# New step orders, two-part first weights, a narrower layer norm and 15 matmuls of a constant tile in an eight-core hybrid decoder trunk

### Which function is being tuned?

```python
def trunk(x, c, bufs_a, bufs_b, hs, reset_first, ...):
    sc = jax.nn.silu(c)
    mod = (jnp.einsum('bd,de->be', sc, w_ada[l]) + b_ada[l])[:, None, :]
    sh_m, sc_m, gt_m, sh_f, sc_f, gt_f = jnp.split(mod, 6, axis=-1)
    h = rms_norm(x, g_mix[l]) * (1 + sc_m) + sh_m
    u = jnp.einsum('btd,de->bte', h, w_in[l]) + b_in[l]
    u_val, u_glu, u_rec, u_y = jnp.split(u, [W_A, 2 * W_A, 2 * W_A + W_B], axis=-1)
    ga = u_val * jax.nn.sigmoid(u_glu)
    ca, nba = causal_dwconv(ga, bufs_a[l], conv_a_w[l], conv_a_b[l])          # width 31, 512 channels
    ya = jax.nn.silu(layer_norm(ca, ln_a_g[l], ln_a_b[l]))
    cb, nbb = causal_dwconv(u_rec, bufs_b[l], conv_b_w[l], conv_b_b[l])       # width 4, 512 channels
    hb, hlast = rg_lru(cb, hs, w_gate_a[l], b_gate_a[l], w_gate_x[l], b_gate_x[l], lru_lambda[l], reset_first)
    yb = hb * jax.nn.gelu(u_y)
    mix = jnp.einsum('bte,ed->btd', jnp.concatenate([ya, yb], axis=-1), w_out[l])
    x = x + gt_m * mix
    h2 = rms_norm(x, g_ffn[l]) * (1 + sc_f) + sh_f
    ff = jnp.square(jax.nn.relu(jnp.einsum('btd,df->btf', h2, w_up[l])))
    x = x + gt_f * jnp.einsum('btf,fd->btd', ff, w_down[l])
    return rms_norm(x, g_final), tails and last states
```

### Which lines change?

The orders of STEPS and STRIPS and of the instructions of TensorE, ScalarE and VectorE in the middle stage are new, and the 16 later modulation steps stand elsewhere. The parameters are split in two transfers, the first two k-blocks of the first recurrent weights are a transfer of their own ahead of the rest, and in the first stage the `rec_m` of the preceding tile may go ahead of `ada_m` (LAG). The layer norm's subtraction, square, variance and scaling are done on the 136 tokens of the core (`xc`) instead of 166, `decay` waits for the first gate alone, and each of the four silu tiles raises `ya_done` by itself. TensorE gets 15 matmuls of `ones_d` by itself (`warm`), whose results nobody reads.

```diff
@@ -61,27 +61,16 @@
...
-ADA_GAP = (2, 1, 1, 1, 2, 1, 1, 1, 1, 1, 1, 1, 1, 1)
 MOD, WMM = "w_ada", "w_mm"
-def mods(gap):
-    first = KD + sum(ADA_GAP[0:gap])
-    return range(first, first + ADA_GAP[gap])
 STEPS = [(MOD, i) for i in range(KD)] + [(WMM, P_REC), (WMM, P_REC + 1)]
-STEPS += [(WMM, n) for n in range(4)] + [(MOD, s) for s in mods(0)]
-STEPS += [(WMM, P_REC + 2)] + [(MOD, s) for s in mods(1)] + [(WMM, P_REC + 2)] + [(MOD, s) for s in mods(2)]
-STEPS += [(WMM, P_REC + 2)] + [(MOD, s) for s in mods(3)] + [(WMM, P_REC + 3)] + [(MOD, s) for s in mods(4)]
-STEPS += [(WMM, P_REC + 3)] + [(MOD, s) for s in mods(5)] + [(WMM, P_REC + 3)]
-for _n in range(4):
-    STEPS += [(WMM, 4 + _n)] + [(MOD, s) for s in mods(6 + _n)]
-for _n in range(J):
-    STEPS += [(WMM, P_Y + _n)] + [(MOD, s) for s in mods(10 + _n)]
+STEPS += [(MOD, KD + 0), (MOD, KD + 1), (MOD, KD + 2), (WMM, 0), (WMM, 1), (WMM, 2), (WMM, 3), (WMM, P_REC + 2),
+          (WMM, P_REC + 2), (WMM, 4), (WMM, 5), (WMM, P_REC + 2), (WMM, P_REC + 3), (WMM, 6), (WMM, P_REC + 3),
+          (WMM, 7), (WMM, P_REC + 3), (MOD, KD + 3), (WMM, P_Y + 0), (MOD, KD + 4), (WMM, P_Y + 1), (MOD, KD + 5),
+          (MOD, KD + 6), (MOD, KD + 7), (MOD, KD + 8), (MOD, KD + 9), (MOD, KD + 10), (MOD, KD + 11), (WMM, P_Y + 2),
+          (MOD, KD + 12), (MOD, KD + 13), (MOD, KD + 14), (WMM, P_Y + 3), (MOD, KD + 15)]
 STEPS += [(WMM, n) for n in range(P_OUT, PIECES)]
@@ -96,9 +85,10 @@
-STRIPS = [("rec", 0, i) for i in range(NC)] + [("rec", 1, 0)] + [("a", n) for n in range(4)]
-STRIPS += [("rec", 2, i) for i in range(NC)] + [("rec", 3, i) for i in range(NC)]
-STRIPS += [("a", 4), ("turn", 1)] + [("a", n) for n in range(5, N_A)] + [("y", j) for j in range(J)]
+STRIPS = [("rec", 0, i) for i in range(NC)] + [("rec", 1, 0)]
+STRIPS += [("a", 0), ("a", 1), ("a", 2), ("a", 3), ("rec", 2, 0), ("rec", 2, 1), ("a", 4), ("a", 5), ("rec", 2, 2),
+           ("rec", 3, 0), ("a", 6), ("rec", 3, 1), ("a", 7), ("rec", 3, 2), ("y", 0), ("y", 1), ("turn", 1),
+           ("y", 2), ("y", 3)]
 STRIPS += [("out", d) for d in range(KD)] + [("none",)]
@@ -115,12 +105,14 @@
...
 N_PAR = 0
-for _name, _n in (("b_in", 16), ("b_ada", 48), ("g_mix", 8), ("g_ffn", 8), ("g_final", 8), ("cab", J), ("lng", J),
-                  ("lnb", J), ("cbb", J), ("bga", J), ("bgx", J), ("lam", J), ("cbw", KB * J), ("caw", KA * J),
+for _name, _n in (("b_ada", 48), ("g_mix", 8), ("pick_m", 2), ("lam", J), ("bga", J), ("bgx", J), ("b_in", 16),
+                  ("g_ffn", 8), ("g_final", 8), ("cab", J), ("lng", J),
+                  ("lnb", J), ("cbb", J), ("cbw", KB * J), ("caw", KA * J),
                   ("h0", J), ("st_a", J * HALO), ("st_b", J * (KB - 1)), ("keep", RESETS), ("reset", RESETS),
-                  ("pick", 2 * GROUPS), ("pick_m", 2)):
+                  ("pick", 2 * GROUPS)):
     PAR[_name] = N_PAR
     N_PAR += _n
+PAR_FIRST = PAR["b_in"]
@@ -139,6 +131,16 @@
...
 SQ = 3
+W_FIRST = 2
+W_REST = 2
+LAG = (0, 0, 0, 1, 2, 2, 2, 2)
+LAMBDA = 4
@@ -191,8 +193,9 @@
...
         tb = sb("tb", [P, J, 2, KB - 1])
-        sq_a = sb("sq_a", [P, J, OWN_A])
-        rstd = sb("rstd", [P, OWN_A])
+        xc = sb("xc", [P, J, MY])
+        sq_a = sb("sq_a", [P, J, MY])
+        rstd = sb("rstd", [P, MY])
         mx = sb("mx", [P, KD, MY])
@@ -208,10 +211,10 @@
...
-        par_in, c_in, wg_in, xo_in = sem("par_in"), sem("c_in"), sem("wg_in"), sem("xo_in")
+        par_first, par_in, c_in, wg_in, xo_in = sem("par_first"), sem("par_in"), sem("c_in"), sem("wg_in"), sem("xo_in")
         x_in = [sem(f"x_in{i}") for i in range(KD)]
         raw_in = [sem(f"raw_in{i}") for i in range(SLOTS)]
-        stored = sem("stored")
+        stored, w_first = sem("stored"), sem("w_first")
         act_ord, dve_ord, pool_ord = sem("act_ord"), sem("dve_ord"), sem("pool_ord")
@@ -315,13 +318,19 @@
...
             sp_.dma_start(c_in_t[:, :, :], c2).then_inc(c_in, 16)
+            sp_.dma_start(par[:, 0:PAR_FIRST], par_d[:, 0:PAR_FIRST]).then_inc(par_first, 16)
             load(0)
-            sp_.dma_start(par[:, :], par_d).then_inc(par_in, 16)
             tile(0)
-            load(1)
+            at = slice(0, W_FIRST * P)
+            sp_.dma_start(raw[:, 2 * SLOT_OF[1][0]:2 * SLOT_OF[1][0] + 2, at], w_mm[LOADS[1][1], :, :, at]).then_inc(w_first, 16)
             for i in range(1, KD):
...
                 load(i + 1)
+                if i == W_REST:
+                    at = slice(W_FIRST * P, D)
+                    sp_.dma_start(raw[:, 2 * SLOT_OF[1][0]:2 * SLOT_OF[1][0] + 2, at],
+                                  w_mm[LOADS[1][1], :, :, at]).then_inc(raw_in[SLOT_OF[1][0]], 16)
+            sp_.dma_start(par[:, PAR_FIRST:N_PAR], par_d[:, PAR_FIRST:N_PAR]).then_inc(par_in, 16)
             load(KD + 1)
@@ -399,20 +408,25 @@
...
+            def row_of(k):
+                act.wait_ge(mm_done, MOD_DONE[k])
+                if k >= 2:
+                    act.wait_ge(turn_m_mm, k - 1)
+                act.activation(row_m[:, k % 2, :], ps[:, ADA_BANK, 0:PAIR], ACT.Copy).then_inc(row_m_out, 1)
+            row_of(0)
             for k in range(KD):
...
                 act.activation(sq[:, at, :], h_full[:, k, 0:TOK], ACT.Square).then_inc(sq_done, 1)
-                act.wait_ge(mm_done, MOD_DONE[k])
-                if k >= 2:
-                    act.wait_ge(turn_m_mm, k - 1)
-                act.activation(row_m[:, k % 2, :], ps[:, ADA_BANK, 0:PAIR], ACT.Copy).then_inc(row_m_out, 1)
-                if k == 1:
+                if k > 0:
+                    row_of(k)
+                if k == LAMBDA - 1:
                     own(act.activation(sp[:, 0, :], col("lam", 0, J), ACT.Abs))
                     act.activation(sp[:, 1, :], sp[:, 0, :], ACT.Exp, scale=-1.0).then_inc(k_a, 1)
-                if k == 2:
+                if k == LAMBDA:
                     act.wait_ge(k_d, 1)
@@ -458,46 +472,51 @@
...
                 mj, aj = m[:, j % 2, :], a[:, j % 2, :]
-                act.wait_ge(th_done, 2 * j + (1 if j in (2, 3) else 2))
+                act.wait_ge(th_done, 2 * j + 1)
                 act.activation(aj, mj, ACT.Exp, scale=k4[:, 1, j:j + 1], bias=k4[:, 1, j:j + 1]).then_inc(a_done, 1)
...
+            def gelu(j):
+                act.wait_ge(mm_done, w_done(P_Y + j))
+                act.activation(gel[:, j, :], ps[:, bank(("y", j)), 0:MY], ACT.Gelu_apprx_tanh,
+                               bias=col("b_in", 3 * J + j)).then_inc(gelu_done, 1)
+            act.wait_ge(k_d, 2)
             rec_bias(0)
             rec_bias(1)
-            act.wait_ge(k_d, 2)
             sigmoid(0)
             sigmoid(1)
-            for j in range(2):
-                gate_out(j, 0)
-                gate_out(j, 1)
-                decay(j)
+            gate_out(0, 0)
+            decay(0)
+            gate_out(0, 1)
+            gate_out(1, 0)
+            decay(1)
+            sigmoid(2)
             rec_bias(2)
+            gate_out(1, 1)
+            sigmoid(3)
+            rec_bias(3)
             gate_out(2, 0)
+            gelu(0)
+            gate_out(2, 1)
             decay(2)
-            gate_out(2, 1)
             row(1)
-            rec_bias(3)
-            sigmoid(2)
-            sigmoid(3)
             gate_out(3, 0)
...
             gate_out(3, 1)
-            for j in range(J):
-                act.wait_ge(mm_done, w_done(P_Y + j))
-                act.activation(gel[:, j, :], ps[:, bank(("y", j)), 0:MY], ACT.Gelu_apprx_tanh,
-                               bias=col("b_in", 3 * J + j)).then_inc(gelu_done, 1)
+            gelu(1)
+            gelu(2)
+            gelu(3)
             row(2)
...
             act.wait_ge(ln_mm, 2)
-            root(rstd[:, :], ps[:, VAR_BANK, 0:OWN_A], rsa_done)
+            root(rstd[:, :], ps[:, VAR_BANK, 0:MY], rsa_done)
             act.activation(spare[:, 1:2], eps[:, :], ACT.Silu)
...
             for j in range(J):
-                for dst, src in ((slice(0, OWN), slice(0, OWN)), (slice(OWN, MY), slice(GA_S, OWN_A))):
-                    last = act.activation(mx[:, j, dst], conv_a[:, j, src], ACT.Silu, scale=col("lng", j), bias=col("lnb", j))
-            last.then_inc(ya_done, 1)
+                act.activation(mx[:, j, :], xc[:, j, :], ACT.Silu, scale=col("lng", j), bias=col("lnb", j)).then_inc(ya_done, 1)
             act.activation(spare[:, 2:3], eps[:, :], ACT.Ln)
@@ -558,16 +577,17 @@
...
-            dve.wait_ge(par_in, 16)
+            dve.wait_ge(par_first, 16)
             own(dve.tensor_scalar(b_scale[:, :], col("b_ada", KD, KD), 1.0, None, ALU.add))
             scaled(0)
-            summed(1)
-            scaled(1)
+            for i in range(1, LAMBDA):
+                summed(i)
+                scaled(i)
             e_, u_, ln_, w_ = (sp[:, n, :] for n in (1, 2, 3, 4))
...
             dve.tensor_scalar(u_, e_, 1.0, None, ALU.add).then_inc(k_d, 1)
-            summed(2)
-            scaled(2)
+            summed(LAMBDA)
+            scaled(LAMBDA)
```

(230 more changed lines are left out.)

### What does the profiler show before the change?

One profiled execution on the slowest core, in us unless ns is written; L12 is line 12 of the kernel. 1 busy time (PEld: TensorE's weight loads), 2 busy tenths in 40 slices (PEclk: granted clock), 3 DMA queues, 4 the chain that ended last, 5 costly groups with the idle time before them and its releaser, 6 DMA issues.

```text
span 344.2 us, 5406 instructions; the slowest of 8 cores (340.8 to 344.2 us)
## 1 busy us (share of the span) xinstructions
PE 288.2 (84%) x1942; PEld 234.0 (68%) x1942; DVE 138.0 (40%) x370; ACT 92.9 (27%) x148; POOL 9.5 (3%) x32
## 2 busy tenths in 40 slices
PE   0269999899699399939940769999999999999993
PEld 0135655686354157726640669999999999999993
DVE  0115644668759939185299314441111100100002
ACT  1241233756561183302920251211001000000001
POOL 2000000000000200000030000000000000000000
PEclk9999999999899699987975769999999999999999
DMA  6999999999975705897991008778879978710001
GB/s 190 308 343 327 339 331 320 319 319 328 345 251 194 238 7 169 309 300 242 308 335 50 0 2 273 239 256 292 289 263 305 296 252 303 275 33 2 0 2 66
DMA packets 15017, 77.61 MB, mean 225 GB/s; under 512 B 3856, under 2 KB 5008, under 8 KB 6288
## 3 DMA queue, kind: packets, MB, share of 16 engines
q1 hardware_dynamic: 14992, 77.27, 68.0%
HBM read 76.57 MB, written 0.70 MB: 225 GB/s over the span
## 4 chain that ended last, share of the span: by engine, by line
PE 70%; DVE 10%; ACT 9%; issue 5%; DMA 4%; SPq 1%; DVEq 0%; ACTq 0%
PE ps L878 46%; PE ps L885 8%; PE ps L901 5%; DMA raw<-w_ada 4%; PE ps L853 3%; PE ps L826 2%; DVE conv_a L635 2%; PE ps L990 2%; DVE cb L653 2%; DVE m L694 1%; PE ps L1012 1%; ACT gx L456 1%; PE ps L835 1%; DVE gx L691 1%; ACT mx L499 1%
## 5 line engine op out<-in xcount | busy, mean ns | idle before, releaser
L878 PE MATMUL ps<-ff,raw 128*128 128x136 f32 x512 | 60.3, 279 | 0.0
L878 PEld LDWEIGHTS ps<-ff,raw 128*128 128x128 f32 x512 | 59.8, 190 | 0.0
L878 PE MATMUL ps<-h,raw 128*128 128x136 f32 x448 | 52.3, 279 | 0.6 <-DVE h L786 0.6
L878 PEld LDWEIGHTS ps<-h,raw 128*128 128x128 f32 x448 | 52.0, 190 | 0.7 <-issue 0.7
L635 DVE SCALAR_TENSOR_TENSOR conv_a<-ga,par,conv_a 128x166 f32<-128x166 f32 x120 | 38.9, 390 | 0.0
L878 PEld LDWEIGHTS ps<-h_a,raw 128*128 128x128 f32 x192 | 27.8, 201 | 11.7 <-issue 11.1
L754 DVE SCALAR_TENSOR_TENSOR x_own<-ps,mod,x_own 128x128 f32<-128x128 f32 (+1 forms) x32 | 7.8, 284 | 68.0 <-PE ps L878 59.6
L878 PE MATMUL ps<-h_a,raw 128*128 128x166 f32 (+1 forms) x192 | 29.4, 311 | 6.3 <-DVE mod L603 5.3
L885 PE MATMUL ps<-h_full,raw 128*128 128x344 f32 (+1 forms) x96 | 33.3, 486 | 0.0
L878 PE MATMUL ps<-h_full,raw 128*128 128x344 f32 (+1 forms) x96 | 29.3, 457 | 0.0
L878 PEld LDWEIGHTS ps<-h_full,raw 128*128 128x128 f32 x96 | 18.3, 194 | 12.2 <-issue 3.5
(11 more groups left out here) (128 smaller groups left out, 260.6 us busy)
## 6 DMA issues: line engine op xcount, KB each, us to landing
raw<-w_mm SPq DMA_DIRECT2D x44, 1024.0 KB, 6.5
raw<-w_ada SPq DMA_DIRECT2D x24, 1024.0 KB, 17.0
h_full<-xt SPq DMA_DIRECT2D x8, 516.0 KB, 21.5
x_own<-xt SPq DMA_DIRECT2D x1, 544.0 KB, 21.1
y<-h SPq DMA_DIRECT2D x2, 272.0 KB, 2.1
par<-par_d SPq DMA_DIRECT2D x1, 209.0 KB, 6.7
wg<-wga SPq DMA_DIRECT2D x2, 64.0 KB, 23.6
wg<-wgx SPq DMA_DIRECT2D x2, 64.0 KB, 18.5
```

The source lines that it names most:

```text
L878: last = mm(ps[:, bank(name), 0:width], piece_at(n)[:, k * P:(k + 1) * P], operand(k0 + k), start=(k0 + at == 0), stop=(k0 + at == of - 1))
```

### How long did it take before?

| what | before |
|---|---|
| time, median of 3 | 345.67 us (345.55 to 345.9) |
| the profiled execution's own time | 345.86 us |
| its span (slowest core; all cores 340.8 to 344.2) | 344.2 us |
| granted TensorE clock, mean of the core shown | 0.939 |
| PE / PEld / DVE / ACT busy over the span | 288.2 / 234.0 / 138.0 / 92.9 us |
| PE busy from 60 to 200 us | 108.1 us of 140 |
| DVE busy from 60 to 200 us | 92.5 us of 140 |
| DMA | 77.61 MB, 225 GB/s over the span, 308 GB/s over the first 75 us |

### What happened to the run time?

The kernel now needs 9.5% less time.

The changed kernel takes 313.0 us (median of 4 runs, 311.76 to 313.64) against 345.78 us before (345.55 to 346.15): ratio 0.9046, 95% interval 0.9017 to 0.9076, or 32.8 us less. The forecast of 310 us and its range hold, but one of the terms under it came out with the wrong sign. In the experiments some executions had cores at a lower mean clock than the others; those times are left out, and where one or none is left the spans of the undisturbed cores stand beside it.

What follows compares the result with a forecast made beforehand. First stage held by loads, middle stage by VectorE, which idles and does taps late, last stage by TensorE's own matmuls. 345.7 less 6 (first), 29 (middle) and 1 (last) gave about 310 us, range 299 to 323.

Steps and rivals of the forecast that it cites:

- VectorE sets the middle stage, and taps belong in its gaps: Middle stage: VectorE is the bottleneck, works 92.5 of 140 us, idles early and does taps late; taps total 38.9 us.
- Both engines have about 91 us side by side: Middle stage: new places of evictions, gates and taps give VectorE and TensorE about 91 us of work each, in parallel.
- The middle stage, 29 us: Middle stage up to the output projection's start: 29 us gained beyond the first stage's 6, projection starting at 166 us.
- the 1 us for the projection: Last stage: perhaps 1 us less at a low clock in the 6.79 us of the output projection's start.
- The walk through the new order with the old durations: Middle stage: walked with the durations of before, taps end near 152 us and the projection starts near 160.
- the 6 us that I added for waits that a walk misses: Middle stage: 6 us added to the walk's 160 us for missed waits, so the projection starts at 166.
- The first stage, 6 us earlier: First stage, ending at 61.75 us before: fewer weights ahead of loads and TensorE's earlier start end it about 6 us earlier.
- The 15 extra matmuls: First stage: they fall where TensorE idles, so they were priced at nothing.
- The layer norm, about 2 us: End of middle stage: narrower layer norm and silu tile by tile take about 2 of the 29 us.
- The strongest way to the other side: Middle stage: four groups' conv_b, gate, decay, recur chain stays serial, VectorE stalls at recur, 348 us; slower overall given 0.03.

### Why the total was right, and which step of it failed

**The main cause.** The kernel is 32.8 us faster because the new orders of the middle stage let VectorE and TensorE work side by side: from 66.3 to 160 us, 93.7 us, VectorE is now busy for 89.0 us and TensorE for 87.8. From the end of the first stage to the last matmul on the layer norm's result a core needs a median of 107.05 us where it needed 145.1, 38 us less, while VectorE's busy sum over the span stays at 137.6 us (138.0 before). Its waits for the scan's decay (14.0 us), the GLU's sigmoid (11.2 us) and strips (8.8 us) are gone, 34.0 us in all. Two runs bound this. With the first stage of before and the new middle stage the kernel took 308.93 us, so nothing of the gain needs the first stage. With the new first stage and the old middle stage it took 351.5 us, so nothing of it comes without the middle stage and its narrower layer norm.

**VectorE sets the middle stage, and taps belong in its gaps: right.** The prediction read from the trace that VectorE idles early and catches up with taps at the end. With 41 of the taps moved back to the end the kernel took 325.7 us, 12.7 us more, and 41 times 0.31 us is 12.7 us; by the stage's length alone it is 13.3 us more.

**Both engines have about 91 us side by side: right (89.0 and 87.8 us), and tighter than I took it.** After the result I held that VectorE alone set the pace and that strips had room. With five modulation steps of 1.0 us put back ahead of strips the kernel took 316.9 us, 3.9 more, and core spans rose by 5.2 us at the median. So the modulation steps' late place is part of the cause: what VectorE does not need soon stands behind what it does. How much of the 38 us each of the other moves brought was not taken apart; beside the taps' 13 us, these 4 and some 2.5 of the layer norm that leaves some 18 us for the orders of strips, gates, evictions and ScalarE's work together.

The granted clock has a part in this that was not taken apart either. For nearly the same number of matmul instructions (538 and 539) from the first stage's end to the projection's take-up, TensorE was busy for 106.3 us before and for 96.3 us now; its mean granted clock there was 0.87 and is 0.98. What this is worth by itself no run shows.

**The middle stage, 29 us: mis-sized.** With the 1 us for the projection the forecast was 30 us for what measured 38. The walk through the new order with the old durations gave 104 us from the first stage's end (about 56) to the projection's start (160); measured on the slowest core it is 103.3 (66.3 to 169.63). The walk came out within a microsecond; the 6 us that I added for waits that a walk misses were not there.

**The first stage, 6 us earlier: failed, with the wrong sign.** The prediction argued that fewer bytes ahead of the second modulation load and an earlier start of TensorE would end the stage at 55.75 us. It ends at 66.3 us on the slowest core, 65.8 at the median, 4.9 later than before. With the first stage of before put back the kernel gained 4.1 us. Three things were overlooked:

- For tiles 1 to 3 the new order does the recurrent matmuls first. TensorE does start early (16.31 us), but then modulation step, row copy, turn and scaling of the next tile follow one another in the open. Between the end of tile 1's modulation step at 22.73 us and the next recurrent matmul at 25.59 us TensorE does 0.59 us of the chain's work. The idle time also brought the half clock: the next twelve recurrent matmuls took 5.41 us on seven of the eight cores, and twelve take 3.71 us at the full clock. The old order covers all that with the same matmuls and runs at 5.13 us per tile. With the modulation step first in all tiles the kernel took 310.8 us, and the stage ended 2.6 us earlier, so this is about half of the loss.
- One square sum moved behind 1.85 us of matmuls, and the root that ScalarE takes of it came into the chain. With that order and all transfers of before the stage still ended at 63.0 us, against 61.2 with the old order as well; the two chains of waits show 1.6 us at this place. No run moved this sum alone.
- The smaller transfers brought nothing. By the bytes ahead of it, 0.96 MB less at some 320 GB/s, the second modulation load should land 3.0 us earlier; with the modulation step first, so that TensorE waits for it, TensorE takes it up at 17.9 to 19.8 us (median 19.3) on the eight cores, against 19.6 to 20.4 (median 19.9) before. Putting all transfers back moved the stage's end by 0.2 us.

The 15 extra matmuls had been priced at nothing, and nothing is what shows of them behind the wait for the second modulation load. With them and the modulation step first, the first six recurrent matmuls there took 2.92 to 3.82 us on the eight cores, median 3.26; with the old first stage, which has none of them, 2.60 to 3.81, median 3.29; later sixes take 1.99 us. On core 0 of the changed kernel the granted clock was 0.50 (1.2 GHz) from 10 to 15 us all the same, behind 4.4 us in which TensorE waited for the first load. The Trainium skill, page "TensorE: Matmul & The Clock Gate", part 1, says that the default state is throttled and that activity releases it; the trace agrees in that the clock was low behind the idle time. No run took them away alone.

**The layer norm, about 2 us: right, 2.5 by the trace alone.** From the last tap's end to the first matmul on a silu tile it was 11.4 us (189.57 to 200.94), and it is 8.8 (160.79 to 169.63). The first matmul on a silu tile follows 0.54 us behind the start of silu (169.09 to 169.63 us), where it followed the 2.68 us of all of them. VectorE's three passes take 0.87, 0.73 and 0.73 us where each took 0.85. No run tried this part alone.

**The strongest way to the other side did not come.** The four groups' chain was to stay serial and VectorE to stall at the scan as before, for 348 us. Its 14.0 us of waits for the decay are gone, and its wait for the second gate is 0.3 us in all.

So that the total came within 3 us was luck in part, as two errors offset one another: 8 us of gain too little in the middle, 10.9 us too much in the first stage.

### What carries over to other kernels?

Where two engines are both partly idle in the same stage, add up each one's busy time there, walk the new order by hand with measured durations, and add little to it for waits: here the walk came out within a microsecond. Fill a dependent engine's gaps with its independent work, and put work whose result is wanted late behind work that feeds another engine; of 5 us put on the wrong side of that line here, 3.9 came out in the time. An engine that starts earlier has won nothing if its first work was what hid a chain of small steps, so look in the old chain of waits for what a matmul was hiding before moving it.

### What did the runs show of the hardware?

Fewer bytes ahead brought a load hardly sooner at the start of the program. With 0.96 MB less ahead, and a first transfer of 35 KB that itself took 3.1 us to land, the second modulation load came 0.6 us earlier at the median and not 3.0. Two things took up the rest, as the eight cores of each kernel show up to the moment when TensorE took up that load. The rate was lower: 155 to 177 GB/s over the first ten microseconds (median 168.5) against 174 to 205 (185.5), and 295 against 320 GB/s from there on, which is 0.4 MB in all. And the 4.5 MB that had moved by then were only 0.57 MB fewer than the 5.0 MB before, so 0.4 MB more of later transfers had gone along. With all transfers put back, and the 15 matmuls kept, the first ten microseconds moved 172 to 205 GB/s again, so the lower rate belongs to the transfers; which of them causes it stays open.

The granted clock of a profile is no guide in the first microseconds. The kernel before shows 1.00 from 0 to 20 us, yet the 16 instructions of its first modulation steps take 1.93 and 1.94 us, and those of later ones 1.07. There the durations tell.

A switch of ScalarE's function set shows as 1.28 us in every trace here, in the changed kernel once ahead of the variance's root (165.41 us) and once between the root and the silu (167.59 us). The Trainium skill, page "ScalarE: Activation LUTs", section "What ACT_TABLE_LOAD costs", gives about 1283 ns for the load, and the rows agree (1283 ns). With the drain that it adds, it comes to about 2.66 us for a switch; here a switch takes 1.31 us, from the end of the root at 167.58 us to the next instruction at 168.89, and the measurement decides.
